# Sums for the second norm from three products, and a reordered first block, in an 8-core decoder layer

## The edit

In the plan of the front, the high/low split of weights moves from the first place within a step to behind softplus; the key sums and what follows them come one step later in the first block; the reciprocal norms of block 1 are spread into bank G1 in place of PB; the logits' weights are loaded ahead of the two zeroing stores. In the joint, the sum of squares of the new x = x + r p (p the gated product, r its reciprocal norm) is put together as sum(x x) + r (2 sum(x p) + r sum(p p)), with the three sums in banks 4, 5 and 6; half of the products x p are made by GpSimd and half by VectorE, the squares by ScalarE. Gate groups 2 and 3 follow the second spread. The first eighth of w_o runs pass by pass over the 8 column groups, each pass with its own wait. The first two pieces of the MLP run interleaved over the eighths of the contraction.

```diff
-        for n, stage in ((0, "ba"), (1, "ba_turn"), (1, "magnitude"), (2, "softplus"), (3, "table"), (4, "cumsum"), (5, "krows"), (6, "ksum"),
-                         (7, "kfactors"), (8, "blocks"), (9, "off_blocks"), (10, "inversion"), (13, "spread_blocks")):
+        late = 1 if b == 0 else 0
+        for n, stage in ((0, "ba"), (1, "ba_turn"), (1, "magnitude"), (2, "softplus"), (3, "table"), (4, "cumsum"), (5 + late, "krows"), (6 + late, "ksum"),
+                         (7 + late, "kfactors"), (8 + late, "blocks"), (9, "off_blocks"), (10, "inversion"), (13, "spread_blocks")):
             put(n0 + n, stage, b)
         for tt in range(NO):
             put(n0 + 5 + tt, "spread", b, tt)
-            put(n0 + 7, "gram", b, tt)
+            put(n0 + 7 + late, "gram", b, tt)
...
-    order = ("split", "blocks", "spread_blocks", "mod_turn", "table", "ba", "ba_turn", "magnitude", "update", "ksum", "spread", "turn", "cumsum", "kfactors", "gram",
-             "y16", "ks", "off_blocks", "apply", "z16", "y32", "z32", "y64", "z64", "krows", "xsquare", "rrms_rows", "xscale", "modulate", "softplus", "lead", "inversion", "mod")
+    order = ("blocks", "spread_blocks", "mod_turn", "table", "ba", "ba_turn", "magnitude", "update", "ksum", "spread", "turn", "cumsum", "kfactors", "gram",
+             "y16", "ks", "off_blocks", "apply", "z16", "y32", "z32", "y64", "z64", "krows", "softplus", "split",
+             "xsquare", "rrms_rows", "xscale", "modulate", "lead", "inversion", "mod")
...
+        rrms_bank = lambda b: "G1" if b == 1 else "PB"
+        banks = lambda t: (rrms_bank(t[1]),) if t[0] == "rrms_rows" else USES[t[0]][t[2]:t[2] + 1] if t[0] == "gram" else USES.get(t[0], ())
...
+                sp.dma_start(wba[:], io["w_ba_cols"]).then_inc(s_wb, 16)
                 for which in range(2):
                     sp.dma_start(io["xD"][which].rearrange("t p i -> p t i"), xc[:]).then_inc(s_xz, 16)
-                sp.dma_start(wba[:], io["w_ba_cols"]).then_inc(s_wb, 16)
...
+                    bank = rrms_bank(b)
+                    out = claim(bank, "rrms_rows", b)
...
+        xx = misc[:, 2 * KD * OW:3 * KD * OW].rearrange("p (k t) -> p k t", k=KD)
...
+        with ExitStack() as sums_ctx:
+            aside = Mem(nc, sums_ctx)
+            xm, pp2 = (aside.sb(x, [P, KD, OW]) for x in ("x_times_product", "product_squares"))
...
-        GATE = ((1, 0), (2, 0), (1, 2 * P), (3, 0))
+        GATE = ((1, 0), (2, 0), (3, 0), (7, 0))
+        XX_BANK, XM_BANK, PP_BANK = 4, 5, 6
+        BY_POOL = KD // 2
...
+                def column_sums(bank, src, d):
                     at = B32 * (d % 4)
-                    return mm(ps[at:at + B32, 0, 0:OW], k["ones"][:, 0:B32], sq[:, d, :], start=(d < 4), stop=(d >= 4), skip_group_check=True)
+                    return mm(ps[at:at + B32, bank, 0:OW], k["ones"][:, 0:B32], src[:, d, :], start=(d < 4), stop=(d >= 4), skip_group_check=True)
+
+                def sum_squares(last_norm, d):
+
+                    pe.wait_ge(s_sq, last_norm * KD + d + 1)
+                    return column_sums(0, sq, d)
...
-                for kk in range(KD):
+                pe.wait_ge(s_oh, 1)
+                pe.wait_ge(s_woh, 1)
+                for d in range(KD):
+                    mm(ps[:, d, 0:OW], wohi[:, 0, d * P:(d + 1) * P], ahi[:, 0], start=True, stop=False)
+                pe.wait_ge(s_ol, 1)
+                for d in range(KD):
+                    mm(ps[:, d, 0:OW], wohi[:, 0, d * P:(d + 1) * P], alo[:, 0], start=False, stop=False)
+                pe.wait_ge(s_wol, 1)
+                for d in range(KD):
+                    mm(ps[:, d, 0:OW], wolo[:, 0, d * P:(d + 1) * P], ahi[:, 0], start=False, stop=False)
+                for kk in range(1, KD):
                     pe.wait_ge(s_ol, kk + 1)
                     pe.wait_ge(s_wol, kk + 1)
                     for d in range(KD):
                         at = slice(d * P, (d + 1) * P)
-                        last = three_pass(nc, ps[:, d, 0:OW], wohi[:, kk, at], wolo[:, kk, at], ahi[:, kk], alo[:, kk], kk == 0, kk == KD - 1)
+                        last = three_pass(nc, ps[:, d, 0:OW], wohi[:, kk, at], wolo[:, kk, at], ahi[:, kk], alo[:, kk], False, kk == KD - 1)
                         if kk == KD - 1:
                             last.then_inc(s_o, 1)
                     if kk == KD // 2 - 1:
                         last.then_inc(s_oq, 1)
-                for which in range(2):
-                    if which == 0:
-                        pe.wait_ge(s_cp, 1)
-                    else:
-                        pe.wait_ge(s_rr, 1)
-                    for d in range(KD):
-                        last = sum_squares(which, d)
-                    last.then_inc(s_sum, 1)
-                    turn_meansq(which)
-                    spread_rrms(which)
-                    if which == 0:
-                        pe.wait_ge(s_cp, KD)
-                        for g in range(LG - 1):
-                            gate_group(g)
-                    else:
-                        gate_group(LG - 1)
-
-                def piece(n, bank, moving_hi, moving_lo, first, stop, ready=None):
+                pe.wait_ge(s_cp, 1)
+                for d in range(KD):
+                    last = sum_squares(0, d)
+                last.then_inc(s_sum, 1)
+                pe.wait_ge(s_cp, XX_BANK + 1)
+                for d in range(KD):
+                    pe.wait_ge(s_xx, d + 1)
+                    column_sums(XX_BANK, xx, d)
+                turn_meansq(0)
+                pe.wait_ge(s_cp, KD)
+                for d in range(BY_POOL):
+                    pe.wait_ge(s_xmp, d + 1)
+                    column_sums(XM_BANK, xm, d)
+                spread_rrms(0)
+                for d in range(BY_POOL, KD):
+                    pe.wait_ge(s_xmv, d - BY_POOL + 1)
+                    column_sums(XM_BANK, xm, d)
+                for d in range(KD):
+                    pe.wait_ge(s_pp, d + 1)
+                    last = column_sums(PP_BANK, pp2, d)
+                last.then_inc(s_three, 1)
+                gate_group(0)
+                turn_meansq(1)
+                gate_group(1)
+                spread_rrms(1)
+                gate_group(2)
+                gate_group(3)
+
+                def piece(n, bank, moving_hi, moving_lo, first, stop):
                     pe.wait_ge(s_wl, n + 1)
                     for kk in range(KD):
-                        if ready is not None:
-                            pe.wait_ge(ready, kk + 2)
                         last = three_pass(nc, ps[:, bank, 0:OW], whi[:, n % RING, kk], wlo[:, n % RING, kk], moving_hi(kk), moving_lo(kk),
                                           first and kk == 0, stop and kk == KD - 1)
                     last.then_inc(s_pm, 1)
                     return last
 
-                for f in range(NF):
-                    if f < 4:
-                        pe.wait_ge(s_cp, KD)
-                    else:
+                pe.wait_ge(s_wl, 2)
+                for kk in range(KD):
+                    pe.wait_ge(s_al, kk + 2)
+                    for f in range(2):
+                        last = three_pass(nc, ps[:, UP_BANK(f), 0:OW], whi[:, f, kk], wlo[:, f, kk], ahi[:, kk], alo[:, kk], kk == 0, kk == KD - 1)
+                        if kk == KD - 1:
+                            last.then_inc(s_pm, 1)
+                gate_turn()
...
+                    a.activation(xx[:, d], x1[:, d], ACT.Square).then_inc(s_xx, 1)
+                for d in range(KD):
                     square(ps[:, d, 0:OW], d, s_o, d + 1)
-                act.wait_ge(s_sum, 1)
                 for d in range(KD):
-                    square(x1[:, d], d, s_x1, d + 1)
-
-                    a.activation(mix[:, d, 0:OWN], x1[:, d, 0:OWN], ACT.Copy, scale=k["mscale"][:, 1, d, 0:1]).then_inc(s_h, 1)
-                act.wait_ge(s_gm, LG - 1)
-                for g in range(LG - 1):
+                    act.wait_ge(s_cp, d + 1)
+                    a.activation(pp2[:, d], mix[:, d], ACT.Square).then_inc(s_pp, 1)
+                for g in range(2):
+                    act.wait_ge(s_gm, g + 1)
                     gate_rows(g)
                 act.wait_ge(s_hs, 3)
                 a.copy(ahi[:, :, OWN:], mix[:, :, OWN:]).then_inc(s_ah, 1)
                 for d in range(KD):
                     act.wait_ge(s_t, KD + d + 1)
                     a.activation(ahi[:, d, 0:OWN], mix[:, d, 0:OWN], ACT.Identity, bias=k["mshift"][:, 1, d, 0:1]).then_inc(s_ah, 1)
-                act.wait_ge(s_gm, LG)
-                gate_rows(LG - 1)
+                    if d in (3, 5):
+                        g = (d + 1) // 2
+                        act.wait_ge(s_gm, g + 1)
+                        gate_rows(g)
...
+                pool.wait_ge(s_o, KD)
+                for d in range(BY_POOL):
+                    pool.wait_ge(s_cp, d + 1)
+                    nc.gpsimd.tensor_tensor(xm[:, d], mix[:, d], x1[:, d], ALU.mult).then_inc(s_xmp, 1)
...
```

(102 more changed lines are left out.)

## The computation

```python
h = rmsnorm(x, g_pre_mix) * (1 + scale_m) + shift_m
proj = h @ w_in
xconv = jax.nn.silu(sum(xp[:, i:i + t] * conv_w[i] for i in range(CONV_WIDTH)))
qa, ka, va = jnp.split(xconv, 3, axis=-1)
beta = jax.nn.sigmoid(b_lg)
g = -jnp.exp(a_log) * jax.nn.softplus(a_lg + dt_bias)
...
mix = jnp.concatenate([o_a, o_b], axis=-1) @ w_o
x = x + gate_m * rmsnorm(mix, g_post_mix)
h = rmsnorm(x, g_pre_ffn) * (1 + scale_f) + shift_f
y = jnp.square(jax.nn.relu(h @ w_up)) @ w_down
x = x + gate_f * rmsnorm(y, g_post_ffn)
```

## The kernel as it stood

| | us |
|---|---|
| median of 3 runs | 846.58 (844.9 to 846.8) |
| the profiled execution | 847.55 |
| span of its slowest core (core 3) | 845.8 |
| spans of the 8 cores | 824.3 to 845.8 |
| TensorE busy, share of the span | 775.1, 92% |
| VectorE / ScalarE / GpSimd busy | 483.3 / 407.3 / 200.6 |
| first matmul of w_o, with the start of VectorE's remainder ahead of it | 578.63, 577.26 |
| first square of w_o's product | 602.62 |
| first matmul of the MLP | 625.92 |

### Profiler output for the unedited kernel

How to read it: one execution, slowest core, us unless ns; L and a number is a source line. 1 busy time by engine, 2 the same in 40 slices (tenths; PEclk the granted TensorE clock), 3 DMA queues, 4 the chain that set the end, 5 groups by cost and what they waited for, 6 DMA issues and landing times. The chain is left out here.

```text
span 845.8 us, 20412 instructions; the slowest of 8 cores (824.3 to 845.8 us)
## 1 busy us (share of the span) xinstructions
PE 775.1 (92%) x8210; PEld 707.0 (84%) x8210; DVE 483.3 (57%) x1199; ACT 407.3 (48%) x961; POOL 200.6 (24%) x404
## 2 busy tenths in 40 slices
PE   5767999999999999998999968897889999999996
PEld 3457988899999999998989955666769999999994
DVE  3455655667565767668783255437375666644444
ACT  2335573736556373737563235536164555433331
POOL 3003675555554545534031000000000000000000
PEclk9997999999999999999999988997767888899998
DMA  8853425141524212112442046896804455455611
GB/s 241 287 163 139 162 70 133 62 134 43 132 55 96 80 33 67 21 30 76 120 130 45 2 125 160 204 211 169 249 1 150 151 164 185 151 185 164 196 55 51
DMA packets 116144, 103.40 MB, mean 122 GB/s; under 512 B 48109, under 2 KB 103706, under 8 KB 115026
## 3 DMA queue, kind: packets, MB, share of 16 engines
q1 hardware_dynamic: 116050, 102.09, 42.2%
HBM read 94.54 MB, written 7.39 MB: 121 GB/s over the span
## 5 line engine op out<-in xcount | busy, mean ns | idle before, releaser
L95 PE MATMUL proj_ps<-h_hi,w_in_hi 128*128 128x260 f32 (+1 forms) x640 | 192.0, 300 | 4.6 <-PEq L90 3.9
L96 PE MATMUL proj_ps<-h_lo,w_in_hi 128*128 128x260 f32 (+1 forms) x640 | 184.3, 288 | 0.0
L97 PE MATMUL proj_ps<-h_hi,w_in_lo 128*128 128x260 f32 (+1 forms) x640 | 183.7, 287 | 0.0
L1120 DVE SCALAR_TENSOR_TENSOR chunk_convolved<-proj_ps,taps,chunk_convolved 128x256 f32<-128x256 f32 x204 | 98.7, 484 | 106.1 <-ACT chunk_convolved L935 88.7
L95 PEld LDWEIGHTS proj_ps<-h_hi,w_in_hi 128*128 128x128 f32 x640 | 123.8, 193 | 11.8 <-issue 9.2
L96 PEld LDWEIGHTS proj_ps<-h_lo,w_in_hi 128*128 128x128 f32 x640 | 123.9, 194 | 0.0
L97 PEld LDWEIGHTS proj_ps<-h_hi,w_in_lo 128*128 128x128 f32 x640 | 123.8, 193 | 0.0
L2591 DVE TENSOR_TENSOR w_lo<-w_raw,w_hi 128x1024 fp32r<-128x1024 f32 x64 | 78.3, 1225 | 56.3 <-ACT w_hi L2523 56.3
L2523 ACT CAST w_hi<-w_raw 128x1024 fp32r<-128x1024 f32 x64 | 66.5, 1040 | 44.6 <-PE out_ps L97 44.6
L95 PE MATMUL out_ps<-mixed_then_h_hi,w_hi 128*128 128x260 f32 x256 | 79.3, 310 | 0.6 <-DVE mixed_then_h_lo L2663 0.6
L935 ACT ACTIVATE chunk_convolved<-proj_ps,taps 128x256 f32<-128x256 f32 x68 | 32.2, 474 | 96.7 <-PE proj_ps L97 96.2
(11 more groups left out here) (510 smaller groups left out, 1707.1 us busy)
## 6 DMA issues: line engine op xcount, KB each, us to landing
w_raw<-in_w_up SPq DMA_DIRECT2D x16, 1024.0 KB, 5.6
w_raw<-in_w_down SPq DMA_DIRECT2D x16, 1024.0 KB, 5.1
w_in_raw<-in_w_in_cols SPq DMA_DIRECT2D x22, 512.0 KB, 3.9
p_w_ada_cols<-in_w_ada_first SPq DMA_DIRECT2D x8, 1024.0 KB, 15.5
w_ada_cols<-in_w_ada SPq DMA_DIRECT2D x8, 1024.0 KB, 9.1
oT<-in_x_prompt SPq DMA_DIRECT2D x14, 512.0 KB, 5.0
x_turned<-in_x_turned SPq DMA_DIRECT2D x28, 256.0 KB, 4.1
w_in_raw<-in_w_ada_cols SPq DMA_DIRECT2D x8, 512.0 KB, 3.8
```

What stands on the lines that cost most here:

```text
L95: nc.tensor.matmul(out, whi, mhi, start=first, stop=False)
L96: nc.tensor.matmul(out, whi, mlo, start=False, stop=False)
L97: return nc.tensor.matmul(out, wlo, mhi, start=False, stop=last)
L1120: v.scalar_tensor_tensor(yb[:, q], pp[:, q, t + 1:t + 1 + OWN], k["taps"][:, t * CC + c:t * CC + c + 1], yb[:, q], ALU.mult, ALU.add).then ...
```

## Timing with the edit

Change in run time: -3.1%.

The kernel after takes 825.11 us (median of 5 runs, 820.24 to 854.05), the one before 846.58 (5 runs, 844.9 to 852.92). The ratio is 0.9693, 95% interval 0.9591 to 0.9794.

A forecast was written before the change was run, and what follows sets the result against it. TensorE, busy 92% of the span, was taken to bound the kernel; front 7, output projection 1.2 and joint 2.5 us sum to 10.7 us, so 846.6 becomes about 836 us, between 828 and 843.

The forecast's parts named there:

- the last one of the sum: Whole kernel: 10.7 us come off the measured 846.6 us, which becomes about 836 us.
- Front, forecast 7 us: Front, first block: up to 10 us at stake from waits and slow chunks, VectorE takes some back, 7 us counted.
- the slow chunks behind the first block's two long waits: Front, first block: two chunks of about 5 us in place of 2.6, after waits at L707 and L735, would go.
- the rest of the front is full of matmuls, so little should be swallowed later: Front after its first block: little of the 7 us won would be lost again; no size given.
- the 3.1 forecast: Front, first block: bank G1 for the reciprocal norms removes TensorE's 3.1 us wait at L707 outright.
- the one part of the change that the forecast had put down as adding little: Front, first block: the later key sums add little; no size given.
- Output projection, forecast 1.2 us: Start of w_o: only the high by high pass is needed first, not the 1.24 us weight remainder; 1.2 us won.
- Joint, forecast 2.5 us: Between output projection and MLP: second sum no longer waits for the new x; net 2.5 us won.
- The forecast combination of about 1.9 us: Joint: combining the three sums needs four dependent VectorE steps, about 1.9 us.
- The prediction's way to a slower result: GpSimd slows VectorE in the joint, TensorE's half clock lasts longer, front chunks meet weight loads: about 850 us, chance 0.04 slower.
- MLP, forecast nothing: MLP: the sum held no term for interleaving its first two pieces.

The follow-up runs named there:

- the joint's part alone: Output projection, joint and MLP as after, front as before, against the kernel before: ratio 0.9928 (0.9885 to 0.9971), about 6 us faster.

## Looking back

### Why the prediction was wrong

**The level it was subtracted from was wrong, and this is the miss.** The step that failed is the last one of the sum, "846.6 us becomes about 836 us": it took 10.7 us off 846.6 us as if that were the time of the program on cores at their usual clock. The program became 10.5 us shorter by its pieces and 11 us by a comparison with more runs of the kernel before (ratio 0.9868, interval 0.9820 to 0.9916, where that kernel takes 837.6 us in the median of the 11 runs compared, out of 19). But 846.6 us held a further 10 us: on two of the eight cores the first half of the MLP took 107.8 and 107.5 us, where the other six took 95.7 to 96.7, with a granted clock of 0.81 against 1.00 for the same instructions. The profile of before showed it: the slowest cores had clocks of 0.916 and 0.930 and spans of 843.2 and 845.8 us, the others 824.3 to 834.3. The right anchor was a kernel of some 836 us (834.3 us on the slowest of the other cores, and 1.75 us from the span to the time of the execution), and the right forecast 825 to 826. Four of the five first timings after the change did not hit that clock, so the measured fall was 21 us. In plain words: about half of the measured outcome is the change, and about half is a slower clock, seen on two cores of the profiled execution. That the change itself spares the chip the slower clock is not what the runs show: with the new joint and MLP and the old front, 5 of 11 executions took 841.83 us or more, about as many as of the kernel before beside them (8 of 19 took 843.34 or more). Why all five first timings before and only one of the five after met it stays open; chance would do.

**Front, forecast 7 us, measured 5.2.** Two steps failed here: that the slow chunks behind the first block's two long waits (3.1 and 3.8 us) would be gone, and that "the rest of the front is full of matmuls, so little should be swallowed later". In the first 60 us of the front TensorE's idle time fell from 9.1 to 6.7 us, but its time at the half clock only from 13.4 to 9.0 us (10.2 in a second profile). The start went as forecast: from the first chunk to the first cumulative sum 30.6 us became 24.7, of which the other bank for the norms is worth 2.3 to 3 us (with the norms put back into bank PB alone, the 2.6 us wait came back and the stretch took 27.1), near the 3.1 forecast, and the new order of the small tasks, with the logits' weights loaded first, the rest. Then the next two blocks gave back 2.8 and 1.2 us. The cause is the one part of the change that the forecast had put down as adding little: with the key sums of the first block one step later, they hold bank PB, the PSUM bank that the small tasks share, when the norms of block 2 want it; TensorE waits 2.6 us there, and all cores run 3.4 to 6.8 us of this block at the half clock. With only that part undone, these two blocks took 37.0 and 43.6 us in place of 39.2 and 45.2 (36.4 and 43.5 before the change), the front 431.9 us in place of 435.6, and the kernel 818.35 in place of 826.16 us, more than the front's pieces account for. It is a loss inside the change; without it the front would have won 9 us. Not foreseen either, in the other direction: the last two stretches of the front, which begin 300 us later, became 1.9 us shorter each. In the traces two waits of 1.8 us for a residual of VectorE shrink to 0.6 us and to nothing there. The gain comes with the front's part, since the joint's part alone leaves the two stretches as before (47.8 and 93.9 us), and it stays with the norms' bank or the late key sums put back; which of the rest makes it was not isolated.

**Output projection, forecast 1.2 us, measured 1.2.** TensorE begins 1.50 us after the first cast in place of 2.76, and the first square comes 24.4 us after it in place of 25.6.

**Joint, forecast 2.5 us, measured 2.5** (22.6 to 20.1 us). The forecast combination of about 1.9 us took 1.8. The 3.5 us won between the two copies of summed squares were cut by 1.2 us behind the second one, where VectorE has x still to update and two gate groups are in TensorE's way. The prediction's way to a slower result, that GpSimd's products slow VectorE, did not come: VectorE reads w_o's product out of its banks in steps of 0.52 us, before the change and after it, when GpSimd multiplies at the same time. The other direction shows, and is small: GpSimd's power of three columns takes 1.31 us while VectorE multiplies x by the product, and 0.85 us in the joint before. The Trainium skill, page "GPSIMD Engine Reference", section 1, says that GpSimd's access to SBUF is shared with VectorE and contends with instructions that have two SBUF inputs. The product is one, and the 1.31 against 0.85 us agree; the second power, also beside two-input instructions, took 0.96 us, so the size of the effect varies.

**MLP, forecast nothing, measured 1.6 us.** The interleaving of the first two pieces had been left out of the sum. Before, each eighth of the first piece started 0.73 us after the last, for three matmuls that take 0.36 us. With the two pieces in turn again and all else kept, the first half of the MLP went from 94.1 back to 95.9 us.

So the terms 7, 1.2, 2.5 and 0 measured 5.2, 1.2, 2.5 and 1.6. That their sum, 10.5 us, is so close to 10.7 is luck: the front was put too high by 1.8 us and the MLP too low by 1.6. What put the measured time outside the range was none of these terms but the level of 846.6 us.

### What to carry to other kernels

Before taking microseconds off a median, look at the spans and granted clocks of all cores: where two cores of eight are 9 to 21 us longer than the others at a lower clock for the same instructions, forecast from the other six and widen the range to both sides. When tasks share a bank in a fixed order, moving one of them a step later is a change for every later user of that bank: follow the list of its users, not only the wait that the move was meant to hide. And where the consumer is faster than its producers at the start of a stage, let it do two outputs on each input before it goes on.

### What the runs showed of the hardware that was not expected

- The granted clock can stay near 0.81 for 100 us of dense matmuls on some cores while others of the same chip, with the same instructions, hold 1.00 (378 against 420 matmuls in 50 us). It came on cores 2 and 3 in one execution and 6 and 7 in another, with and without the change. The Trainium skill, page "TensorE: Matmul & The Clock Gate", section "Seeing it yourself", describes a limiter that takes a whole die to 13/16 of the full clock. The level agrees, 13/16 being 0.81; the reach does not: in both executions the other two cores of the die kept 95.7 to 96.7 us for the same half of the MLP, and in the profiled executions of the kernel after all eight cores ran it with a granted clock of 0.99 to 1.00.
- Waits of the same length cost differently. With a wait of 2.6 us ahead of the norms of block 2, all eight cores ran 3.4 to 6.8 us of that block at the half clock; with one of 2.6 us ahead of the key sums in its place, four of eight did and four held the full clock, and the front was 3.7 us shorter.
- GpSimd's power of three columns (128 partitions, fp32) took 0.85 us with VectorE idle, and 1.31 us beside VectorE's products of two SBUF operands, on all eight cores.
